# Adding expert results to the residual rows on chip, by one-hot products

## What was changed

Nothing is scattered any more. Beside the table of tokens, routing now places a table of gates; the slots stand twice, on partitions 0 to 63 and 64 to 127, so that both halves of an item's result, which lie in the two partition halves of PSUM, find their gate. After an item VectorE multiplies the result by gate and `g2` (`y_gated`). ScalarE rounds it to float32r, and VectorE puts what rounding dropped below it (`y_parts`: 64 rows of rounded value, 64 of remainder). `token_hot` has a one where a slot belongs to a token. During the next item's up projection, after steps 6, 9, 12 and 15 of its 16, TensorE multiplies one 128-token tile of `token_hot` with `y_parts` into four PSUM banks, and VectorE adds these to the rows of `x1`. The banks are also those of the transposed rows. After the loop the last item's four tiles follow, and `x1` is stored.

```diff
-        y_sb = at("y_sb", [SLOTS, D], F32, 83968)
+        y_parts = at("y_parts", [P, D], F32R, 83968)
+        y_gated = at("y_gated", [P, D // 2], F32, 94208)
+        token_hot = at("token_hot", [P, S], F32R, 55296)
...
@@ sync @@
-            hold(sp, m_used, ITEM_PIECES * items)
-            hold(sp, y_scattered, 16 * items)
-            y_rows = y_dram.rearrange("(t p k) d -> t p k d", p=P, k=2)
-            for u in range(2 * TT):
-                t, cols = half_tile(u)
-                sp.dma_start(y_in[:, t, :, cols], y_rows[t][:, :, cols]).then_inc(y_back[u], 16)
...
+            for t in range(TT):
+                hold(sp, hot_taken, TT * items + t + 2)
+                sp.dma_start(out_rows[t], x1[:, t, :]).then_inc(fin_stored, 16)
...
@@ gpsimd: the scatter leaves the loop, the gather stays @@
-                hold(pool, y_scattered, 16 * i)
-                pool.sem_inc(y_free, 1)
-                pool.tensor_copy(idx_out[:, :], table[:, 1, bass.ds(i, 1)]).then_inc(idx_ready, 1)
-                hold(pool, idx_ready, 2 * i + 4)
-                hold(pool, y_ready, 2 * i + 4)
-                scatter()
...
@@ scalar, in the loop @@
-                act.wait_ge(m_used, ITEM_PIECES * i + ITEM_PIECES)
-                act.wait_ge(y_free, i + 1)
-                act.activation(y_sb[:, 0:D // 2].rearrange("p (b n) -> p b n", b=2), psum[0:SLOTS, 0:2, :], ACT.Copy).then_inc(y_ready, 1)
...
+                act.wait_ge(y_ready, 1 + i + 1)
+                act.wait_ge(hot_done, TT * i + TT)
+                for n in range(2):
+                    act.activation(y_parts[0:SLOTS, D // 2 * n:D // 2 * (n + 1)], y_gated[SLOTS * n:SLOTS * (n + 1), :], ACT.Copy).then_inc(y_rounded, 1)
...
@@ vector @@
+            def add_hot(g, t):
+
+                dve.wait_ge(hot_done, g + 1)
+                for n, bank in enumerate((2, 6)):
+                    cols = slice(D // 2 * n, D // 2 * (n + 1))
+                    xv = x1[:, t, cols].rearrange("p (b n) -> p b n", b=2)
+                    m = dve.tensor_tensor(xv, xv, psum[:, bank:bank + 2, :], ALU.add)
+                return m
+
             with dve.Fori(0, items) as i:
                 body = Chain(dve, dve_chain, links + 3 * i)
+                for t in range(TT):
+                    add_hot(TT * i + t, t).then_inc(hot_taken, 1)
                 take_x(i + 1)
...
+                dve.tensor_scalar(token_hot[:, :], token_row[:, :], slot_token[:, bass.ds(i, 1)], None, ALU.is_equal)
+
                 dve.wait_ge(m_used, ITEM_PIECES * i + ITEM_PIECES)
-                dve.wait_ge(y_free, i + 1)
-                dve.tensor_copy(y_sb[:, D // 2:D].rearrange("p (b n) -> p b n", b=2), psum[SLOTS:P, 0:2, :]).then_inc(y_ready, 1)
...
+                dve.scalar_tensor_tensor(y_gated[:, :].rearrange("p (b n) -> p b n", b=2), psum[:, 0:2, :], slot_gate[:, bass.ds(i, 1)],
+                                         g2_row[:, :].rearrange("p (b n) -> p b n", b=2), ALU.mult, ALU.mult).then_inc(y_ready, 1)
+                for n in range(2):
+                    cols = slice(D // 2 * n, D // 2 * (n + 1))
+                    dve.wait_ge(y_rounded, 2 * i + n + 1)
+                    m = dve.tensor_tensor(y_parts[SLOTS:P, cols], y_gated[SLOTS * n:SLOTS * (n + 1), :], y_parts[0:SLOTS, cols].bitcast(F32), ALU.subtract)
+                m.then_inc(y_split, 1)
+
+            for t in range(TT):
+                add_hot(TT * items + t, t).then_inc(hot_taken, 1)
...
@@ tensor @@
+            def add_rows(g, t):
+
+                pe.wait_ge(hot_taken, g + 1)
+                for bank, b in ((2, 0), (3, 1), (6, 2), (7, 3)):
+                    m = mm(psum[:, bank, :], token_hot[:, P * t:P * (t + 1)], y_parts[:, DE * b:DE * (b + 1)], start=True, stop=True)
+                m.then_inc(hot_done, 1)
...
                         mv = mm(psum[SLOTS:P, 4, :], xT[:, k, :], m_raw[c + 1][:, cols], start=k == 0, stop=k == KT - 1)
-                    mu.then_inc(m_used, 1)
-                    mv.then_inc(m_used, 1)
-
+                        if k in (6, 9, 12, 15):
+                            if k == 6:
+                                pe.wait_ge(y_split, i + 1)
+                            if k % 4 == 3:
+                                mu.then_inc(m_used, 1)
+                                mv.then_inc(m_used, 1)
+                            add_rows(TT * i + (k - 6) // 3, (k - 6) // 3)
+                        elif k % 4 == 3:
+                            mu.then_inc(m_used, 1)
+                            mv.then_inc(m_used, 1)
+
+                pe.wait_ge(hot_taken, TT * i + TT + 1)
                 hold(pe, xg_in, 16 * i + 32)
                 transpose_rows()
```

More of the change, by code:

```diff
@@ L92, in constants @@
         one_head[h, h] = 1.0
-    iota = np.broadcast_to(np.arange(SLOTS, dtype=np.float32), (P, SLOTS))
+    iota = np.broadcast_to(np.arange(P, dtype=np.float32) % SLOTS, (P, P))
+    token_row = np.broadcast_to(np.arange(S, dtype=np.float32), (P, S))
     token = np.arange(TT)[None, :, None] * P + np.arange(P)[:, None, None] + np.zeros((1, 1, 2), int)
-    entry = np.stack([token, 2 * token + np.arange(2)[None, None, :]], 1) - NOWHERE
+    entry = token - NOWHERE
     c = {
@@ L104, in constants @@
         "iota": np.ascontiguousarray(iota),
-        "entry": entry.reshape(P, 2, 2 * TT).astype(np.float32),
+        "token_row": np.ascontiguousarray(token_row),
+        "entry": entry.reshape(P, 2 * TT).astype(np.float32),
     }
@@ L215, in hybrid_block @@
         shift2 = at("shift2", [P, D], F32, m_at[11])
-        table = at("table", [SLOTS, 2, TABLE], I32, 65792)
+        table = at("table", [SLOTS, TABLE], I32, 65536)
+        slot_token = at("slot_token", [P, TABLE], F32, 65760)
+        slot_gate = at("slot_gate", [P, TABLE], F32, 65984)
         idx_in = at("idx_in", [SLOTS, 1], I32, 66208)
-        idx_out = at("idx_out", [SLOTS, 1], I32, 66240)
         gates = at("gates", [P, TT, 2], F32, 66272)
@@ L226, in hybrid_block @@
         aT = at("aT", [P, FT, SLOTS], F32, 82944)
-        y_sb = at("y_sb", [SLOTS, D], F32, 83968)
+        y_parts = at("y_parts", [P, D], F32R, 83968)
+        y_gated = at("y_gated", [P, D // 2], F32, 94208)
+        token_row = at("token_row", [P, S], F32, 49152)
+        g2_row = at("g2_row", [P, D // 2], F32, 51200)
+        token_hot = at("token_hot", [P, S], F32R, 55296)
         strict = at("strict", [P, P], F32, C0 + 512)
         ones2 = at("ones2", [P, P], F32, C0 + 1024)
-        iota = at("iota", [P, SLOTS], F32, C0 + 1536)
-        route_b = at("route_b", [P, NG + NE], F32, C0 + 1792)
-        entry = at("entry", [P, 2, 2 * TT], F32, C0 + 1952)
+        iota = at("iota", [P, P], F32, C0 + 1536)
+        route_b = at("route_b", [P, NG + NE], F32, C0 + 2048)
+        entry = at("entry", [P, 2 * TT], F32, C0 + 2208)
         route_w = at("route_w", [P, KT, NG + NE], F32, 57920)
@@ L262, in hybrid_block @@
         per_i = small_buffer("per_i", [P, 2, TT * 2], I32)
-        slot_hot = small_buffer("slot_hot", [P, 2 * TT, SLOTS])
+        slot_hot = at("slot_hot", [P, 2 * TT, P], F32, 61440)
         column_hot = small_buffer("column_hot", [P, 2 * TT, TABLE])
@@ L271, in hybrid_block @@
         assert where[0] <= C0
-        y_in = at("y_in", [P, TT, 2, D], F32, 0)
-        g2_row = at("g2_row", [P, D], F32, 67584)
-        fin = at("fin", [P, TT, D], F32, 75776)
         o_dram = dram("o_dram", [2 * NH, P, S])
@@ L279, in hybrid_block @@
         h2_dram = dram("h2_dram", [S, D])
-        y_dram = dram("y_dram", [2 * S, D])
         x_rows = A["x"].rearrange("a (t p) d -> (a t) p d", p=P)
@@ L401, in hybrid_block @@
         y_ready = sem("y_ready")
[L402 to L407, removed]
+        y_rounded = sem("y_rounded")
+        y_split = sem("y_split")
+        hot_done = sem("hot_done")
+        hot_taken = sem("hot_taken")
+        add_row_in = sem("add_row_in")
         fin_stored = sem("fin_stored")
@@ L438, in head_out @@
             return o_back2[:, k - 10, :] if k < 12 else ret_out[:, k - 12, :]
-        def half_tile(u):
-            return u // 2, slice(D // 2 * (u % 2), D // 2 * (u % 2 + 1))
         @block.sync
@@ L526, in _ @@
                 sp.nop()
-            hold(sp, xgT_done, items + 1)
+            for t in range(TT):
+                hold(sp, hot_taken, TT * items + t + 2)
+                sp.dma_start(out_rows[t], x1[:, t, :]).then_inc(fin_stored, 16)
             hold(sp, xg_in, 16 * items + 32)
-            sp.dma_start(g2_row[:, :], mod_flat[3 * D:4 * D].partition_broadcast(P)).then_inc(g2_in, 16)
-            hold(sp, m_used, ITEM_PIECES * items)
-            hold(sp, y_scattered, 16 * items)
-            y_rows = y_dram.rearrange("(t p k) d -> t p k d", p=P, k=2)
-            for u in range(2 * TT):
-                t, cols = half_tile(u)
-                sp.dma_start(y_in[:, t, :, cols], y_rows[t][:, :, cols]).then_inc(y_back[u], 16)
[L538 to L543, removed]
+            sp.wait_ge(fin_stored, 16 * TT)
```

(57 more changed lines are left out.)

## The computation

```python
x = x + g1 * mix
h2 = rms_norm(x, norm2_w[l]) * (1.0 + sc2) + sh2
...
def expert_block(args):
    x_i, e = args
    return (jax.nn.silu(x_i @ w1[e]) * (x_i @ w3[e])) @ w2[e]

yb = lax.map(expert_block, (xb, block_e))
y = jnp.zeros((N + 1, D), yb.dtype).at[slot_tok].add(yb.reshape(-1, D) * slot_w[:, None])
...
x = x + g2 * y.reshape(B, S, D).astype(x.dtype)
```

## Baseline

| | |
|---|---|
| time, median of 3 runs (lowest, highest) | 2333.41 us (2331.43, 2336.17) |
| profiled execution: its time, its span | 2330.79 us, 2329.2 us |
| TensorE busy (PE) | 1875.1 us, 81% |
| VectorE busy (DVE) | 858.7 us, 37% |
| ScalarE busy (ACT) | 412.7 us, 18% |
| moved by DMA | 648.91 MB |
| the chain that ended last: DMA of item weights; products of the up projection; products with `w2` | 35%; 7%; 1% |

### Its profile

The page is one execution under the profiler, slowest core; times in us unless marked ns, Lnnn a source line. Parts: engine busy times, 40 slices in busy tenths (PEclk is TensorE's granted clock), DMA queues, the critical chain, the costliest instruction groups (busy, mean ns, idle before and its releaser), DMA issues.

```text
span 2329.2 us, 25848 instructions
## 1 busy us (share of the span) xinstructions
PE 1875.1 (81%) x8599; PEld 1134.0 (49%) x8599; DVE 858.7 (37%) x1020; ACT 412.7 (18%) x623; POOL 148.3 (6%) x230
## 2 busy tenths in 40 slices
PE   1389989999998999899768877777777787778781
PEld 1258668768776878677653322222222232222220
DVE  6975545535555555533461111111111111111115
ACT  2132232232223221522110000000000000000001
POOL 2000000000000000200000000000000000000000
PEclk8589989999998999899879999998899999998996
DMA  8945335516444544652529999999999999999986
GB/s 333 370 156 188 127 127 181 198 55 217 172 163 143 201 145 145 225 171 90 206 96 402 410 415 409 415 405 402 397 408 406 398 406 400 408 391 395 402 328 239
DMA packets 138688, 648.91 MB, mean 279 GB/s; under 512 B 15808, under 2 KB 15928, under 8 KB 83840
## 3 DMA queue, kind: packets, MB, share of 16 engines
q1 hardware_dynamic: 128384, 608.22, 67.8%
q0 software_dynamic: 10240, 39.84, 4.9%
HBM read 636.95 MB, written 29.92 MB: 286 GB/s over the span
## 4 chain that ended last, share of the span: by engine, by line
PE 47%; DMA 37%; DVE 10%; issue 3%; ACT 1%; POOL 1%; SPq 1%; DVEq 0%; ACTq 0%; POOLq 0%; PEldq 0%
DMA m_raw<-in_w 35%; PE psum L1355 10%; PE psum L1357 10%; PE psum L1356 10%; PE psum L1600 7%; DVE ada_acc L947 2%; PE psum L1619 1%; DMA ada_raw<-in_w_ada 1%; PE psum L1387 1%; PE psum L1445 1%; PE psum L1494 1%; PE psum L1386 1%; PE psum L1482 1%; DVE h L1189 1%; PE psum L1388 1%
## 5 line engine op out<-in xcount | busy, mean ns | idle before, releaser
L1600 PE MATMUL psum<-m_raw,xT 128*64 128x512 f32 x1056 | 487.9, 610 | 110.2 <-DMA m_raw<-in_w 108.8
L1355 PE MATMUL psum<-w_hi,act_hi 128*128 128x512 f32 x1152 | 463.9, 403 | 33.0 <-DVE w_lo L991 23.5
L1601 PE MATMUL psum<-m_raw,xT 128*64 128x512 f32 x1056 | 490.3, 612 | 0.0
L1357 PE MATMUL psum<-w_hi,act_lo 128*128 128x512 f32 x1152 | 453.0, 393 | 0.0
L1356 PE MATMUL psum<-w_lo,act_hi 128*128 128x512 f32 x1152 | 452.6, 393 | 0.0
L1619 PE MATMUL psum<-m_raw,aT 128*64 128x512 f32 x528 | 297.0, 727 | 115.5 <-DVE aT L1294 115.5
L1600 PEld LDWEIGHTS psum<-m_raw,xT 128*64 128x64 f32 x1056 | 141.2, 140 | 430.3 <-issue 430.0
L1620 PE MATMUL psum<-m_raw,aT 128*64 128x512 f32 x528 | 296.9, 727 | 0.0
L991 DVE TENSOR_TENSOR w_lo<-w_raw,w_hi 128x1024 fp32r<-128x1024 f32 x144 | 176.2, 1224 | 274.5 <-ACT w_hi L737 272.1
L1355 PEld LDWEIGHTS psum<-w_hi,act_hi 128*128 128x128 f32 x1152 | 219.0, 190 | 84.5 <-issue 29.4
L1280 DVE COPY xT<-psum 128x512 f32<-128x512 f32 x34 | 23.5, 692 | 602.1 <-PE psum L1580 602.1
(11 more groups left out here) (259 smaller groups left out, 1330.0 us busy)
## 6 DMA issues: line engine op xcount, KB each, us to landing
m_raw<-in_w SPq DMA_DIRECT2D x396, 1024.0 KB, 25.2
ada_raw<-in_w_ada SPq DMA_DIRECT2D x128, 512.0 KB, 3.5
w_raw<-in_w_in SPq DMA_DIRECT2D x112, 512.0 KB, 4.8
ada_raw<-in_w_ada SPq DMA_DIRECT2D x32, 1024.0 KB, 7.3
w_raw<-in_w_out SPq DMA_DIRECT2D x32, 512.0 KB, 4.0
y_in<-y_dram SPq DMA_DIRECT2D x8, 1024.0 KB, 13.5
x_st<-in_x POOLq DMA_DIRECT2D x4, 1024.0 KB, 8.7
x<-in_x POOLq DMA_DIRECT2D x4, 1024.0 KB, 9.8
```

The source lines that it names most:

```text
L1355: mm(psum[:, t, :], act_hi[:, k, tok], wh, start=k == 0, stop=False)
L1357: m = mm(psum[:, t, :], act_lo[:, k, tok], wh, start=False, stop=k == KT - 1)
L1600: mu = mm(psum[0:SLOTS, 4, :], xT[:, k, :], m_raw[c][:, cols], start=k == 0, stop=k == KT - 1)
L1601: mv = mm(psum[SLOTS:P, 4, :], xT[:, k, :], m_raw[c + 1][:, cols], start=k == 0, stop=k == KT - 1)
```

## Timing with the edit

The edit cost 5.1% of the run time.

The kernel after took 2450.74 us, the median of 4 runs (2447.73 to 2451.67). Its ratio to the kernel before is 1.0506, with a 95% interval from 1.0493 to 1.0518: 117 us slower. The profiled execution's span went from 2329.2 to 2450.1 us, 120.9 us more, with fewer bytes moved (631.89 MB, before 648.91 MB).

What follows compares the result with a forecast made beforehand. The prediction had memory pacing the expert loop before and TensorE's chain after: 2333 + 122 (loop) - 22 (end stage) = 2433 us, plus 2 us for larger tables, 2435 us; 8 times in 10 between 2390 and 2475.

Steps and rivals of the forecast that it cites:

- The sixteen products: Expert loop, TensorE: sixteen float32r products an item, 0.23 us apart, 3.6 us; plus 0.6 us handovers and 0.4 us shape changes.
- The bare wait: Expert loop: after the fourth group TensorE waits for VectorE's addition before transposing the next rows, 2.6 us an item.
- The room: Expert loop: TensorE's waits for weights, 101.7 us over some 29 items, leave its own chain 3.5 us an item.
- The net of 3.7 us an item: Expert loop: 7.2 us an item added to TensorE's chain against 3.5 us of room; 122 us over 33 items.
- The end stage: After the loop: 46.7 us replaced by 25 us of gating, rounding, splitting, four 3.7 us rounds and a store; 22 us less.
- The scatters' bytes: DMA queues in the loop: 8.4 MB fewer, 21 us if memory sets the pace, worth nothing once TensorE does.
- The start: Outside the loop and end stage: 2 us more for larger tables.
- The strongest counter-case: Expert loop: additions hide, products fit 3.5 us, memory keeps the pace; 2290 us. Chance of a faster kernel: 0.08.

## Afterwards

### Why the prediction was right, and where its sizes were off

The main cause: the change moved the loop's pace from memory to TensorE's own chain. The sixteen one-hot products an item (four groups of four), with the wait for VectorE's last addition, made that chain 36.32 us an item, where memory had brought items in 32.36 us and could now bring them in 31.48 us. With both halves cut in the loop (one product a group, additions of a sixteenth, so that most sums are left out) the kernel took 2290.7 us instead of 2450.7 us, and TensorE waited for weights again, 11.7 us between 1300 and 2200 us. With either half cut alone it took 2378 to 2380 us, still slower than the 2333.4 us before. Neither half is the whole cost, and their shares do not add up: 70 and 73 us alone, 160 us together.

- **Direction and mechanism right.** The prediction said that TensorE's chain had a few us of room an item, that products and a bare wait would use up more than that, and that the end stage would give back about 22 us. The trace after shows no wait for weights in the loop, and 2435 us were forecast for 2450.7 us measured.
- **The sixteen products: close.** The prediction had 3.6 us for products, 0.4 us for changing product shapes and 0.6 us for handovers, 4.6 us in all. Measured: 1.22 us a group, 4.9 us. Inside the loop the trace has no wait of these products for VectorE. Four products at 0.226 us are 0.90 us; the other 0.32 us a group I put down to the change from two 64-column halves to all columns and back. The Trainium skill says in "TensorEngine Tiling (Array Packing)", section "Key Properties", that a change of the tiling mode drains TensorE; the 0.32 us agrees with it, though no run here took the change of shape alone.
- **The bare wait: right.** For VectorE's last addition, ahead of the next rows' transposes, 2.6 us were predicted and 2.63 us measured. Waiting for half of the last addition alone shortened the stretch to the transposes by 1.14 us and the kernel by 70.6 us.
- **The room: undersized.** The prediction took TensorE's recorded waits for weights, 101.7 us, over some 29 items of 31.07 us: 3.5 us an item. But the 528.12 us between two item starts hold 16 items and not 17, so an item took 33.0 us there, and the waits fall on 27 items: 3.8 us each. The larger part of the miss lies elsewhere. An early item of the kernel before, whose weights were already there, took 27.58 us (the bare chain), so the room in the mean item of 32.36 us was 4.8 us. What the recorded waits left out lies at least in part in slower products: those with `w2` took 8.92 us in the mean and 8.44 us in that early item.
- **The clock: missing from the sum.** Against the bare chain the stretch to the transposes grew by 7.65 us, to 21.49 us; the two stretches behind it, whose work is unchanged, went from 13.74 to 14.84 us, 1.1 us more. The reason is seen in the records of the products with `w2`: after 3.5 us in which TensorE idles until the gated activation comes, they begin 0.85 us apart (granted clock 0.50, 1.2 GHz) and become 0.43 us apart, 2.4 GHz, only later. In the bare chain three or four of the sixteen were slow, after the change three to seven; in most items the transposes ahead of them were slower too (that stretch is 5.70 us in the mean for 5.30 us). With the idle time filled by twelve useless products, all those with `w2` ran 0.43 us apart, 6.92 us for 8.53 us, and the kernel whose transposes wait for half of the last addition went from 2380.2 to 2343.0 us. The Trainium skill's "TensorE: Matmul & The Clock Gate", section "HAM oscillation — how this bites in real kernels", describes a loop whose wait lets the clock drop so that each round begins at the low clock. The trace agrees: in every item of the kernel after, three to seven of the sixteen records behind the wait ran at the low clock.
- **Two misses that cancelled.** The room was taken 1.3 us too small, the chain 1.5 us too short (0.45 us to the transposes, 1.1 us of clock). That they nearly cancelled is luck. The net of 3.7 us an item stood against 4.0 us in the mean of 31 items, and 122 us against 135.5 us for the whole loop, in which the first item is 7.7 us longer and the last 5.1 us.
- **The end stage: 19.1 us gained for 22 us.** The four rounds of products and additions after the loop took 4.52 us each for the 3.7 us reckoned: a group's four products ran 2.08 us, at a granted clock of 0.50, where they had taken 1.20 us in the loop. The gating, rounding and splitting ahead of them took 5.1 us, about the 5 us reckoned.
- **The scatters' bytes: right for this kernel, too small as a price.** They were worth nothing while TensorE set the pace, since TensorE waited for no weights in the loop. With the groups left out of the loop an item took 31.48 us, 0.88 us less than before, 29 us in all against the 21 us of the estimate; no run left out the scatters alone, so how much of the 29 us is theirs is not shown.
- **The start: 4.5 us for 2 us.** The loop began that much later, but 2.8 us of it stood there ahead of routing, whose first transposes began at 1158.65 us for 1155.89 us. From there to the loop are 62.7 us for 61.0 us, so the larger tables can have cost 1.7 us, near the 2 us reckoned. Most of the 2.8 us is not the change's: with only the additions in the loop shortened, the same transposes began at 1156.71 us.

The strongest counter-case, additions hidden and products within the room at 2290 us, priced the memory pace well: without products and additions in the loop the kernel took 2286.0 us. It did not happen because its condition, 3.5 or even 4.8 us of room for 7.65 us of new chain, failed.

### What to carry to other kernels

Work that is moved on chip to spare a memory stage is free only up to the room that its new engine has per round; take it as the length of a round less the length of one that waits for nothing (here 4.8 us), for the recorded waits alone gave 3.8 us, and count how many rounds lie between the two starts that you use. An accumulation spread between products hides its additions all but the last, so let what follows depend on the part of the last one that it truly needs: here one semaphore was worth 70 us. And when several cuts of different size end at the same time, look at the clock and make two of the cuts together before calling it a floor.

### What the runs showed of the hardware that was not expected

Three kernels, with 1.14, 2.01 and 2.79 us cut from the stretch ahead of the transposes, all took 34.13 to 34.15 us an item. In them 4, 6 and 7 of the sixteen records of the products with `w2` ran at the low clock from the second item on: what was saved ahead was spent there. The kernel after alternated, with items of 35.3, 36.8 and 36.95 us. With the 2.01 us and the 2.79 us cut together, items 4 to 14 held 30.71 to 30.78 us, again nearly one length, before waits for weights set in. So the gain from a shorter chain came in steps: 2.79 us cut gave no more than 1.14 us, and both cuts gave 3.4 us at once. Why the loop settles at just these lengths is left open; filling the idle time took the item to 33.06 us, so the clock is part of it.
